# A gated decoder layer: output products of the branches in two pieces of two matmuls

### What does this kernel compute?

```python
o = jnp.stack([o_pool, o_diff, o_mem], axis=2)          # each (B, S, 512)
y = jnp.einsum('bsnc,ncd->bsnd', o, w_branch)           # the output product of each branch
g = jax.nn.sigmoid((gates + b_gate).reshape(b, s, N_BRANCH, d))
merged = jnp.sum(g * y, axis=2)
out = jnp.einsum('bsd,de->bse', merged, w_out)
return layer_norm(DEEPNORM_ALPHA * x + out, ln_out_g, ln_out_b)
```

### Which lines change?

`y` joins the kinds that the planner places in pieces. Since a product `y` has four matmuls and the other kinds eight, the number of matmuls of an item comes from a new function. In TensorE's program the waits and the claim of the bank come with the first piece.

```diff
-HALVED = ("k", "v", "q", "z", "mq", "u", "g", "out")
+HALVED = ("k", "v", "q", "z", "mq", "u", "g", "out", "y")
...
+def pieces_of(item):
+
+    return 4 if item[0] == "y" else 8
...
-        self.t = t + weight_of(item) * (1.0 if part is None else (part[1] - part[0]) / 8.0)
-        if part is None or part[1] == 8:
+        self.t = t + weight_of(item) * (1.0 if part is None else (part[1] - part[0]) / pieces_of(item))
+        if part is None or part[1] == pieces_of(item):
             self.finish(item)
...
-        return weight_of(item) * (PART_MM / 8.0 if part else 1.0)
+        return weight_of(item) * (PART_MM / pieces_of(item) if part else 1.0)
...
-            self.part_way = (item, k + PART_MM) if k + PART_MM < 8 else None
-            self.spent += weight_of(item) * PART_MM / 8.0
+            self.part_way = (item, k + PART_MM) if k + PART_MM < pieces_of(item) else None
+            self.spent += weight_of(item) * PART_MM / pieces_of(item)
...
             elif kind == "y":
                 _, s, dt_, n = item
-                if n == 1:
+                begins = part is None or part[0] == 0
+                if begins and n == 1:
                     e.wait_ge(S["ot"], N["ot"][s])
                     if s == LAST:
                         e.wait_ge(dve, nDVE["read", ("ET", s, 3)])
-                elif dt_ == 0:
+                elif begins and dt_ == 0:
                     for c in range(4):
                         e.wait_ge(dve, nDVE["read", ("mb" if n else "pmap", s, c)])
...
-                k = take(item)
-                group(item, None, k, 512, [(lhs[cc], Ot[:, 4 * n + cc, :]) for cc in range(4)])
+                if begins:
+                    take(item)
+                group(item, part, BANK[item], 512, [(lhs[cc], Ot[:, 4 * n + cc, :]) for cc in range(4)])
```

### Where does the old version spend its time?

One profiled execution on the slowest core, in us unless ns is written; L12 is line 12 of the kernel. 1 busy time (PEld: TensorE's weight loads), 2 busy tenths in 40 slices (PEclk: granted clock), 3 DMA queues, 4 the chain that ended last, 5 costly groups with the idle time before them and its releaser, 6 DMA issues.

```text
span 2396.3 us, 65322 instructions; the slowest of 8 cores (2378.6 to 2396.3 us)
## 1 busy us (share of the span) xinstructions
PE 2076.8 (87%) x21852; PEld 1055.5 (44%) x22232; DVE 1151.3 (48%) x1896; ACT 1643.3 (69%) x1593; POOL 499.5 (21%) x614
## 2 busy tenths in 40 slices
PE   4674788899988999899989999998989998998984
PEld 2342344444444444444444444444444444444441
DVE  5355464662566327743565444266542274244215
ACT  2342576677767777677777777877777777878880
POOL 2122122232112112211122211132121111112102
PEclk9787899999999999999999999999999999999986
DMA  8688787988755466454656554555734653454440
GB/s 218 139 174 198 187 203 160 233 202 194 215 153 164 126 194 180 144 148 117 205 156 170 157 185 118 145 156 164 209 104 112 205 142 92 119 178 118 118 150 36
DMA packets 411559, 382.58 MB, mean 160 GB/s; under 512 B 251952, under 2 KB 318896, under 8 KB 405040
## 3 DMA queue, kind: packets, MB, share of 16 engines
q1 hardware_dynamic: 403824, 352.13, 51.6%
q0 software_dynamic: 7424, 26.25, 7.6%
HBM read 336.50 MB, written 83.76 MB: 175 GB/s over the span
## 4 chain that ended last, share of the span: by engine, by line
PE 67%; ACT 9%; DVE 7%; issue 6%; DMA 6%; SPq 2%; POOL 2%; DVEq 0%; ACTq 0%; POOLq 0%
PE ps L1311 40%; PE ps L1385 12%; PE ps L1352 9%; ACT sb_pt L1580 7%; PE ps L1363 2%; ACT sb_pt L1590 1%; DMA hres<-sb_row 1%; DMA sb_kbuf<-ktd 1%; PE ps L1407 1%; PE ps L1356 1%; DMA ktd<-sb_sto 1%; POOL sb_erc L2009 1%; SPq L2155 1%; PE ps L1417 1%; DMA wbf_v<-w_v 1%
## 5 line engine op out<-in xcount | busy, mean ns | idle before, releaser
L1580 ACT ACTIVATE sb_pt<-ps,sb_small 128x2048 bf16<-128x2048 f32 x456 | 896.7, 1966 | 248.0 <-PE ps L1352 245.1
L1590 ACT ACTIVATE sb_pt<-ps,sb_small 128x256 bf16<-128x256 f32 (+3 forms) x692 | 494.1, 763 | 288.0 <-PE ps L1363 112.3
L1311 PE MATMUL ps<-sb_xTt,sb_wr 128*128 128x512 bf16 x2413 | 616.5, 383 | 59.0 <-DMA sb_xTt<-xd 10.5
L1385 PE MATMUL ps<-sb_vbuf,sb_pt 128*128 128x65 bf16 x10580 | 472.9, 196 | 20.5 <-DMA sb_vbuf<-vd 14.5
L1385 PEld LDWEIGHTS ps<-sb_vbuf,sb_pt 128*128 128x128 bf16 x10580 | 381.7, 99 | 178.8 <-issue 174.3
L1352 PE MATMUL ps<-sb_QX,sb_kbuf 32*128 32x512 bf16 (+3 forms) x1600 | 287.4, 354 | 77.4 <-ACT sb_pt L1580 31.5
L1311 PEld LDWEIGHTS ps<-sb_xTt,sb_wr 128*128 128x128 bf16 x2592 | 225.5, 98 | 267.0 <-issue 69.9
L1352 PE MATMUL ps<-sb_QT,sb_kbuf 32*128 32x512 bf16 (+3 forms) x1608 | 287.4, 353 | 41.0 <-ACT sb_pt L1590 19.2
L1912 DVE SCALAR_TENSOR_TENSOR sb_fb<-sb_fb,ps 128x512 f32<-128x512 f32 x192 | 131.8, 687 | 313.3 <-PE ps L1311 296.5
L2003 POOL TENSOR_TENSOR sb_mvr<-sb_mvr,sb_expo 128x1 f32<-128x1 f32 x100 | 91.3, 913 | 636.8 <-DVE sb_mvr L1646 539.3
L1311 PE MATMUL ps<-sb_xT,sb_wr 128*128 128x512 bf16 x710 | 183.3, 389 | 7.6 <-DVE sb_xT L1528 2.6
(11 more groups left out here) (129 smaller groups left out, 2197.3 us busy)
## 6 DMA issues: line engine op xcount, KB each, us to landing
sb_wr<-wbf_cb SPq DMA_DIRECT2D x412, 256.0 KB, 3.5
sb_kbuf<-ktd SPq DMA_DIRECT2D x218, 128.0 KB, 3.7
sb_vbuf<-vd SPq DMA_DIRECT2D x218, 128.0 KB, 4.4
sb_wbr<-wbf_br SPq DMA_DIRECT2D x64, 384.0 KB, 4.1
sb_row<-x_own SPq DMA_DIRECT2D x32, 512.0 KB, 6.8
hres<-sb_row SPq DMA_DIRECT2D x32, 512.0 KB, 5.3
sb_row<-x_oth SPq DMA_DIRECT2D x32, 512.0 KB, 5.4
sb_wv<-wbf_out SPq DMA_DIRECT2D x16, 1024.0 KB, 7.1
```

Of the source, the lines that this page charges most:

```text
L1311: ins = e.matmul(bank(k, n), lhsT=pairs[i][0], rhs=pairs[i][1], start=(i == 0), stop=(i == len(pairs) - 1))
L1385: ins = e.matmul(ps[:, a0:a0 + VCOL], lhsT=pt[:, t.kt % 2, c * 512 + qb * 128:c * 512 + (qb + 1) * 128], rhs=vb[:, kv, 0:VCOL], start=(s.f ...
L1580: e.activation(out=pt[:, :, :].rearrange("p a (c q) -> p (a c) q", c=2)[:, :, t.lo:t.hi], in_=ps[:, 0:2048].rearrange("p (g q) -> p g q", ...
L1590: e.activation(out=pt[:, par, :].rearrange("p (c q) -> p c q", c=2)[:, :, t.lo:t.hi], in_=ps[:, 2 * par * 512:(2 * par + 2) * 512].rearran ...
```

### What were the times without the change?

| what | value |
|---|---|
| median of 3 runs | 2403.26 us |
| lowest run | 2391.66 us |
| highest run | 2563.74 us |
| the profiled execution, its own time | 2397.81 us |
| its span on the slowest core (4) | 2396.3 us |
| spans of the eight cores | 2378.6 to 2396.3 us |
| TensorE busy | 2076.8 us (87%) |
| ScalarE busy | 1643.3 us (69%) |
| VectorE busy | 1151.3 us (48%) |
| weight loads of products `y` with `sb_wbr` | 736 (184 products of four) |
| duration of one matmul of them, median | 379 ns |

### What was predicted before the run?

The prediction took TensorE to bound the attention stages. From 2403 us it took 4 us of saved waits, added 5 us of switches and subtracted a few microseconds for low runs: 2397 us, range 2375 to 2425 us.

### What happened to the run time?

Change in run time: -0.53%.

| | before | after |
|---|---|---|
| median of all runs | 2407.8 us (18 runs, lowest 2391.66) | 2389.96 us (18 runs, lowest 2383.65) |
| ratio after to before, 95% interval | | 0.9947 [0.9933, 0.9961] |
| profiled execution, span of the slowest core | 2396.3 us (core 4) | 2386.7 us (core 6) |
| TensorE / ScalarE / VectorE busy on that core | 2076.8 / 1643.3 / 1151.3 us | 2068.0 / 1648.9 / 1156.8 us |
| weight loads on TensorE | 22232 | 22232 |

TensorE's work is the same to the last weight load.

The account below looks back on a forecast made before the run.

Parts of the forecast that it names:

- Where the change acts: Attention stages: TensorE is the bound, and only its idle time before scores, 88.5 us in 138 waits, can be won.
- How often: Products y placed during attention: some 50 of the 184 would truly split.
- The saved wait: Waits before scores: y is 14% of filler weight loads, so pieces touch 12 us and may save a third, 4 us.
- The price of switches: TensorE between scores and pieces of y: some 50 splits cost an extra switch of 0.1 us each, 5 us.
- The starting point: Time before the change: 2403 us, less the few microseconds by which the lowest and profiled runs lie under the median.
- Banks held longer: Split y occupies banks 6 and 7, fillers come late: 0.3 us for each of 184, 55 us, 2455 us; chance 0.04.
- After attention nothing is gained: End of the kernel: the last products and the final normalisation stay whole, so nothing is gained there.

### Why was the prediction right about the range and wrong in three terms?

The forecast was 2397 us in a range of 2375 to 2425 us, no change beyond 2%. Measured was 2389.96 us, 0.9947 [0.9933, 0.9961] of the time before: within 2%, and faster by about 13 us where the sum of costs and savings said about zero.

Some words first. Attention runs in eight slots, numbered 0 to 7, as steps of scores on TensorE and exponentials on ScalarE. Fillers are all the other work of TensorE, which the planner places between the steps. The first output product `y` comes in slot 2, so the time from slot 2 to the end holds all that the change does.

The main cause of the measured gain is that TensorE waits less for ScalarE before scores, 75.9 us instead of 87.8 (mean of the cores), because 46 of the 184 output products have two of their four matmuls before the scores of a step and two behind its values. The two in front fill the time until ScalarE has finished its exponentials, without making the scores late. Putting just these 46 back in one piece behind the values, with every other instruction in the order of the changed kernel, took the ratio from 0.9947 to 0.9994 [0.9976, 1.0012], and the time from slot 2 to the end from 1950.0 to 1962.4 us; the kernel before needs 1960.2. Put back in one piece ahead of the scores they took 1964.3 us.

- Where the change acts: the prediction called TensorE the bound and the waits before scores the only thing to win. That held. These waits went from 87.8 to 75.9 us, and with the 46 whole again to 86.4 us behind the values and 91.2 us ahead of the scores.
- How often: it guessed that 50 products would truly split. 46 did.
- The saved wait was mis-sized. The prediction gave the products the share of all waits that they have of the fillers, so that the pieces touch 12 us, and let them save a third of that, 4 us. Measured were 11.9 us. The share does not say where the waits are. Added up from slot 2 on (medians of six cores), 7.3 of 12.6 us are saved before the last filler. The other 5.3 us are saved behind it, at the end of attention, which the prediction did not look at: 7 steps had no filler there before, 3 have none now. Filling that end gained only together with the pieces: with nothing split and only the fillers stretched over the last slot, slot 2 to the end took 1961.8 us.
- The price of switches between scores and pieces was too high. It set some 50 splits at 0.1 us each, 5 us. But fillers stand between scores and values anyhow. A split moves two matmuls into a neighbouring run of fillers; the planner's list has 801 such runs instead of 796, so an estimate with the prediction's own 0.1 us is 0.5 us. At the one place that was compared, the split took 2.35 us from line to line, and the product whole ahead of the scores the same 2.35 us.
- The starting point was too low. The prediction took about 7 us off the 2403 us before, because the lowest and the profiled run lay under the median. Over the executions that the ratio compares, the median of the kernel before is 2402.4 us, so nothing was to be taken off. Its terms gave 2404 us; that the forecast of 2397 us lies nearer to the measured 2389.96 us is luck.
- Banks held longer: named as the strongest way to a slower time, with 55 us (and 2455 us, where 2403 + 55 makes 2458). Waits of fillers for VectorE, which empties banks and also makes inputs, rose from 77.2 to 83.8 us (from the first exponential on, mean of the cores), and stand at 79.8 and 81.0 us in the kernels with the 46 whole, in the same order. So 3 to 4 us of waits for VectorE come with the split and the rest with the order. How much of them is for banks was not taken apart; all of it is far from 55 us.
- Visible waits do not close the sum. From slot 2 to the end the time fell by 10.2 us, TensorE's idle time by 6.0 us (137.7 to 131.7, medians of the cores). The other 4.2 us are in "busy". Gaps under the tails of matmuls are one explanation: where a product stood whole ahead of the scores, the next scores came 0.2 us later with no wait printed. The clock is another. This was not taken apart.
- After attention nothing is gained: 59.6 us before, 59.3 us after. That held.

What stays open is how many of the 46 are needed. With only the products of slots 0 to 2 in pieces, 20 split, and all planned anew, slot 2 to the end took 1950.3 us, as good as with all in pieces, and slots 5 to 7 took 1116.9 us against 1117.3. Yet in the order of the changed kernel, making the other 26 whole costs 6.7 us. So the 6.7 us are what those splits are worth in an order made for them, not what a planner would lose without them; which of its moves makes up for them was not traced, and the end-to-end time of that kernel rests on six undisturbed dies (2381.6 us, against 2377.2 with all in pieces). Nor does this tell that a planner's new order is always neutral.

### What carries over to other kernels?

When filler work is threaded between the steps of a chain of two engines, the size of a piece matters at the few places where the time until the other engine is done is shorter than the piece. Count those places, and price each at up to what can move: here 0.43 us, of which undoing the split cost 0.3 us a place at 46 of 184 products, and the change as a whole gained 10.2 us, 0.22 us a place. A share of all waits in proportion to the share of work gave 4 us, a third of the 11.9 us measured. Look at the end of the chain as well, where fillers run out. To learn whether a re-planned order or the edit itself brings the gain, keep the new order and undo the edit alone, at either end of the split; and undo it in two disjoint sets, whose costs should add and stay in their own stretches. Such a cost holds for the fixed order; what a plan without the edit would lose takes a run planned anew.

### What did the runs show of the hardware?

At the end of attention the granted clock tells how thin TensorE's work has become. Windows of core 4 before the change, then of core 6 after it:

```profile
2290.00:2318.00 28.00, 27.38 (x281) 13.21 (x283) 3.50 (x5) 25.22 (x19) 2.58 (x2) 1.00 0.49 144
2318.00:2345.00 27.00, 11.46 (x153) 7.74 (x152) 4.17 (x9) 12.62 (x13) 1.66 (x1) 0.60 0.28 114
```

```profile
2290.00:2318.00 28.00, 27.37 (x282) 13.40 (x285) 3.50 (x5) 24.94 (x19) 3.17 (x3) 1.00 0.38 97
2318.00:2345.00 27.00, 15.07 (x131) 7.72 (x131) 8.57 (x15) 7.76 (x11) 6.32 (x5) 0.75 0.43 166
```

In the clock records of all eight cores the stretch at half clock (1.2 instead of 2.4 GHz) lasts 27.3 us before the change and 13.7 us after it. Before, it begins 13 to 15 us ahead of the end of the last exponentials, after two steps without fillers, before whose scores TensorE waited 0.36 and 1.65 us (core 4); after, it begins within 1 us of that end. The Trainium skill states in "TensorE: Matmul & The Clock Gate", Part 1, that the clock gate is set by how busy the engine has been recently; the trace agrees. At half clock the scores' matmuls are drawn 0.61 us long instead of 0.39, and the next step came 2.86 us later instead of 2.64 (2321.02, 2323.66 and 2326.52 us in the timeline before the change). Behind attention the shorter halved stretch bought nothing that can be seen: the time after attention is 59.6 and 59.3 us, and TensorE is busy in 26.9 of the last 60 us (core 4 before) and 25.4 of the last 59.7 (core 6 after).

The part of the program ahead of any change, slots 0 and 1, took 351.7 us in one execution (before), 356.9 in another (after) and 360.6 in a third (the kernel with only the last slot's filler goal changed). Waits of scores for the loads of keys in slot 0 were 10.0, 13.3 and 13.6 us in them (mean of the cores). With such spread in a single execution, a difference of 10 us is read from a stretch that the edit touches, or from many runs.
